# Attention's PE order: transpose groups between chunks of the coming scores, copies split anew

### What is the reference?

```python
HEAD_DIM, heads, kv_heads = 64, 8, 2
# context: 256 queries on 256 keys; latent: 1024 queries on 256 cached + 1024 own keys
def one_block(qblk):                     # 128 queries of each head
    s = jnp.einsum('bqkgd,bskd->bkgqs', qblk, k) * scale
    p = jax.nn.softmax(s, axis=-1)
    return jnp.einsum('bkgqs,bskd->bqkgd', p, v)
```

### Which lines change?

In turn i PE now goes: chunk 0 of the scores of i+1, group 4 of i-1, chunk 1 of the scores, group 0 of i, chunk 2 of the scores, group 1 of i, the products of i-1, groups 2 and 3 of i. ACT copies group 4 of i-1, groups 0 and 1 of i, then takes the exponentials of i+1. DVE takes the maxima of i+1, copies the output of i-1 and groups 2 and 3 of i, and then scales both heads of i+1. `uses`, the order in which the two banks are handed out, follows. The matmuls, their sizes and the tiles are the same. A context unit has one chunk and one group, and its order on PE stays as it was.

```diff
@@ -1061,12 +1061,17 @@
     tiles = [[(r, a) for r in range(2) for a in range(nk)] for _, _, _, nk in pairs]
     groups = [[tl[g:g + 4] for g in range(0, len(tl), 4)] for tl in tiles]
     gfirst = [sum(len(g) for g in groups[:i]) for i in range(N + 1)]
-    by_dve = [g >= 3 for gr in groups for g in range(len(gr))]
+    by_dve = [g in (2, 3) for gr in groups for g in range(len(gr))]
+    last = lambda i: [len(groups[i]) - 1] if i >= 0 and len(groups[i]) > 1 else []
     uses = []
-    for i in range(N):
-        late = len(groups[i]) - 1
-        uses += [("t", i, g) for g in range(max(1, late))] + ([("o", i - 1, 0)] if i else []) + ([("t", i, late)] if late else [])
-    uses.append(("o", N - 1, 0))
+    for i in range(N + 1):
+        uses += [("t", i - 1, g) for g in last(i - 1)]
+        if i < N:
+            uses += [("t", i, g) for g in range(min(2, len(groups[i])))]
+        if i:
+            uses.append(("o", i - 1, 0))
+        if i < N:
+            uses += [("t", i, g) for g in range(2, len(groups[i]) - 1)]
     at = {use: n for n, use in enumerate(uses)}
     with ExitStack() as ctx:
         sb, ps, sem = scope(nc, ctx, "att")
@@ -1134,18 +1139,25 @@
 
             for j in range(len(chunks[0])):
                 scores(0, j)
-            for i in range(N):
-                late = len(groups[i]) - 1
-                if i + 1 < N:
-                    for j in range(len(chunks[i + 1])):
-                        scores(i + 1, j)
-                for g in range(max(1, late)):
-                    transposes(i, g)
+            for i in range(N + 1):
+                coming = [j for j in range(len(chunks[i + 1]))] if i + 1 < N else []
+                for j in coming[0:1]:
+                    scores(i + 1, j)
+                for g in last(i - 1):
+                    transposes(i - 1, g)
+                for j in coming[1:2]:
+                    scores(i + 1, j)
+                if i < N:
+                    transposes(i, 0)
+                for j in coming[2:]:
+                    scores(i + 1, j)
+                if i < N and last(i):
+                    transposes(i, 1)
                 if i:
                     products(i - 1)
-                if late:
-                    transposes(i, late)
-            products(N - 1)
+                if i < N:
+                    for g in range(2, len(groups[i]) - 1):
+                        transposes(i, g)
 
         @block.scalar
         def _(act):
@@ -1158,18 +1170,25 @@
                     nc.scalar.activation(p[:, i % 2, r, 0:nk * P], s_ps[:, r, 0:nk * P], ACT.Exp, bias=nmax[:, 2 * i + r:2 * i + r + 1],
                                          accum_out=total[:, 2 * i + r:2 * i + r + 1]).then_inc(exped, 1)
 
+            def copy(i, g):
+                n = len(groups[i][g])
+                act.wait_ge(tr, gfirst[i] + g + 1)
+                nc.scalar.activation(pT[:, i % 2, 4 * g:4 * g + n, :].rearrange("p a c -> p (a c)"),
+                                     bank("t", i, g)[:, 0:n * P], ACT.Copy).then_inc(act_out, 1)
+
             exps(0)
             for i in range(N):
+                for g in last(i - 1):
+                    copy(i - 1, g)
                 if i >= 2:
                     act.wait_ge(pv, i - 1)
-                for g, group in enumerate(groups[i]):
-                    if by_dve[gfirst[i] + g]:
-                        continue
-                    act.wait_ge(tr, gfirst[i] + g + 1)
-                    nc.scalar.activation(pT[:, i % 2, 4 * g:4 * g + len(group), :].rearrange("p a c -> p (a c)"),
-                                         bank("t", i, g)[:, 0:len(group) * P], ACT.Copy).then_inc(act_out, 1)
+                copy(i, 0)
+                if last(i):
+                    copy(i, 1)
                 if i + 1 < N:
                     exps(i + 1)
+            for g in last(N - 1):
+                copy(N - 1, g)
 
         @block.vector
         def _(dve):
@@ -1207,13 +1226,12 @@
             for i in range(N):
                 if i + 1 < N:
                     maxes(i + 1)
+                if i:
+                    output(i - 1)
+                copy(i, 2)
                 copy(i, 3)
                 if i + 1 < N:
                     normalise(i + 1, 0)
-                if i:
-                    output(i - 1)
-                copy(i, 4)
-                if i + 1 < N:
                     normalise(i + 1, 1)
             output(N - 1)
```

### What did one profiled run look like?

The page is one execution under the profiler, slowest core; times in us unless marked ns, Lnnn a source line. Parts: engine busy times, 40 slices in busy tenths (PEclk is TensorE's granted clock), DMA queues, the critical chain, the costliest instruction groups (busy, mean ns, idle before and its releaser), DMA issues. The chain is left out here.

```text
span 3934.0 us, 55891 instructions
## 1 busy us (share of the span) xinstructions
PE 3694.5 (94%) x23427; PEld 2829.8 (72%) x23427; DVE 2174.8 (55%) x3334; ACT 1170.8 (30%) x2220; POOL 214.9 (5%) x253
## 2 busy tenths in 40 slices
PE   7997788999799999999899999999998799999998
PEld 3443556664388888888689999899854688888886
DVE  3327557764644444434278888888957444444434
ACT  3101125543311111111255555545534111111112
POOL 1010000000000000000000000000000000000000
PEclk9999889999899999999899999999999899999999
DMA  6341010004778988888511101110233588988886
GB/s 202 125 143 66 17 54 1 1 19 144 263 233 267 286 271 269 264 259 264 181 35 31 36 19 37 32 37 31 103 125 123 188 267 273 281 275 267 259 263 240
DMA packets 507081, 614.97 MB, mean 156 GB/s; under 512 B 16722, under 2 KB 466948, under 8 KB 501072
## 3 DMA queue, kind: packets, MB, share of 16 engines
q1 hardware_dynamic: 480432, 511.81, 40.5%
q0 software_dynamic: 23136, 88.96, 7.3%
q10 hardware_dynamic: 3264, 10.63, 0.7%
HBM read 558.20 MB, written 53.15 MB: 155 GB/s over the span
## 5 line engine op out<-in xcount | busy, mean ns | idle before, releaser
L1908 PE MATMUL moe_pgu<-step_hnT,expert_w 128*128 128x160 f32 x8192 | 1131.5, 300 | 4.8 <-DVE step_hnT L2048 3.1
L1908 PEld LDWEIGHTS moe_pgu<-step_hnT,expert_w 128*128 128x128 f32 x8192 | 1117.8, 191 | 18.1 <-issue 18.0
L2139 DVE TENSOR_TENSOR moe_hT<-moe_sg,moe_pgu 128x160 f32<-128x160 f32 x256 | 82.0, 321 | 694.7 <-PE moe_pgu L1908 669.7
L2448 PE MATMUL l_psm<-step_hnT,rec_w 128*128 128x256 f32 x1920 | 425.1, 381 | 1.6 <-ACT step_hnT L2653 1.6
L2448 PEld LDWEIGHTS l_psm<-step_hnT,rec_w 128*128 128x128 f32 x1920 | 363.1, 191 | 49.1 <-ACT step_hnT L2653 2.2
L1996 ACT ACTIVATE moe_sg<-moe_pgu 128x160 f32<-128x160 f32 x256 | 77.5, 303 | 1028.5 <-PE moe_pgu L1908 1022.9
L2452 PE MATMUL l_psm<-rec_w,step_hnT 128*128 128x256 f32 x1280 | 280.1, 380 | 0.0
L2452 PEld LDWEIGHTS l_psm<-rec_w,step_hnT 128*128 128x128 f32 x1280 | 242.0, 190 | 31.5
L462 PE MATMUL hin_psm<-step_hnT,hin_w 128*128 128x512 f32 (+1 forms) x576 | 215.8, 531 | 2.7 <-DVE step_hnT L566 2.7
L1879 PE MATMUL moe_pol<-moe_wT,moe_hS 128*64 128x512 f32 x720 | 210.9, 592 | 0.0
L462 PEld LDWEIGHTS hin_psm<-step_hnT,hin_w 128*128 128x128 f32 x576 | 109.4, 194 | 109.9 <-issue 87.2
(11 more groups left out here) (531 smaller groups left out, 5408.2 us busy)
## 6 DMA issues: line engine op xcount, KB each, us to landing
expert_w<-in_moe_w_gu SPq DMA_DIRECT2D x256, 1024.0 KB, 11.4
down_w<-in_moe_w_down SPq DMA_DIRECT2D x128, 1024.0 KB, 14.0
late_w<-in_mod_w POOLq DMA_DIRECT2D x24, 1024.0 KB, 5.2
rec_w<-in_r_w_in SPq DMA_DIRECT2D x40, 512.0 KB, 4.0
scratch_xm<-op_x ACTq DMA_DIRECT2D x20, 512.0 KB, 2.6
scratch_xn<-op_xn POOLq DMA_DIRECT2D x20, 512.0 KB, 5.4
mod_w<-in_mod_w SPq DMA_DIRECT2D x8, 1024.0 KB, 16.7
op_mod<-in_mod_w SPq DMA_DIRECT2D x8, 1024.0 KB, 8.1
```

The source lines that it names most:

```text
L1908: m = nc.tensor.matmul(pgu[2 * (f % 2) + part][:, :], w[j][:, k, (f % 2) * P:(f % 2 + 1) * P], ring[:, k, e % 8, :], start=(k == 0), stop= ...
L2139: nc.vector.tensor_tensor(hT[:, f, :], sg[:, f % 2, :], pgu[2 * (f % 2) + 1][:, :], ALU.mult).then_inc(multiplied, 1)
L2448: m = nc.tensor.matmul(pz[i % 3][:, 0:2 * P], parts[n // NZU][:, k, :], hnT[:, k, c0:c0 + 2 * P], start=(k == 0), stop=(k == KD - 1))
```

### How long did it take before?

| | before |
|---|---|
| median of three runs | 3933.51 us |
| profiled execution, own time | 3935.82 us |
| its span | 3934.0 us |
| mean granted TensorE clock | 0.972 |
| PE busy over the span | 3694.5 us (94%) |
| DVE busy | 2174.8 us (55%) |
| ACT busy | 1170.8 us (30%) |

### Faster or slower?

The kernel needs nearly the same time, 0.27% more.

The changed kernel takes 3946.05 us (median of ten runs, 3939.9 to 3951.05) against 3935.14 us for the kernel before in ten runs (3930.52 to 3940.04). The ratio is 1.0027, with a 95% interval of 1.0018 to 1.0037: slower by 10.9 us, where 17 us less was forecast.

A forecast was written before the change was run, and what follows sets the result against it. Attention was taken as bound by PE with waits in it: a turn falls from 8.24 to 7.65 us, 0.59 us less; 30 turns save 17 us, giving 3916.5 us, between 3909 and 3931 us.

The forecast's parts named there:

- 17 us less: Whole kernel: about 30 attention turns each 0.59 us shorter, none taken back by later stages, giving 3916.5 us.
- the ring: Attention: chain over scores, maxima, exponentials and the next scores; claimed to take 7.4 to 7.7 us a turn.
- Both waits of PE for banks still being copied: Latent turn: 0.36 us before groups 2 and 3, 0.40 us before the products; both, 0.76 us, should go.
- the 7.48 forecast: Latent turn: PE's own work, 7.48 us of 8.24 us, which the change was to leave alone.
- some cost for split scores: Latent turn: allowance for taking the scores apart, included in the 7.65 us forecast for a turn.
- The 4.6 us from chunk 2 to the next chunk of the second head: Two maxima of 1.486 us, the second head's exponential of 1.325 us and an estimated 0.3 us of handovers.
- The 2.8 us from there back to the end of chunk 2: PE, chunk 0 to chunk 2: 1.7 us of scores and two groups of 0.55 us, 2.8 us.
- The strongest way to slower: DVE scales late; with 1.8 us of handovers group 0 waits: 8.5 us a turn, 3941 us; slower's chance 0.06.
- About 30 turns at the full clock: Attention: about 30 turns run at clock 1.0, each gaining 0.59 us.
- the first ones, at 0.50: Attention's first one or two turns: at clock 0.50 PE is busy 19.25 of 20 us, so they gain little.
- 30 x 0.59 us: Attention: about 30 turns times 0.59 us saved a turn, put at 17 us in all.

### Why was the prediction wrong?

The main cause is that the scores of the coming unit are taken apart by transposes. That does two things. The added boundaries between small blocks cost PE about 0.7 us a turn. And the last chunk ends later, with the maxima, the exponentials and the next scores hanging from it: this ring now takes 8.41 us and sets the turn, which was 8.24 us. The blocks alone would have cost less than the 1.05 us of waits that they filled; blocks and ring wait together cost more.

The proof is in four runs. The changed kernel with all its scores in one block again takes 3925.39 us, 0.9969 times the kernel before (0.9958 to 0.9981), where the changed kernel is at 1.0027. The kernel before with nothing but two groups put between the chunks takes 3945.78 us, about as long as the whole change (3946.05 us). The changed kernel with the maxima over half the scores, which shortens the ring and nothing on PE, takes 7.96 us a turn: 0.45 us of the 8.41 us were the ring's wait, and the rest is PE's own work, up from about 7.2 us. The same edit left the kernel before at 8.24 us a turn.

Point by point:

- Both waits of PE for banks still being copied, 0.36 and 0.40 us, were to go: right, but for about 0.1 us ahead of group 3, and they were larger than forecast. By starts, groups 0 to 3 took 2.96 us in the kernel before (702.46 to 705.42 us), where a group alone takes 0.59 us and each further one in the block 0.44, 1.9 us: about 1.05 us were waits. PE's own work was thus nearer 7.2 us a turn than the 7.48 forecast.
- The change was to leave PE's work alone, with "some cost for split scores" inside a turn of 7.65 us, 0.17 us above 7.48: this is the first step that failed. With the ring's wait taken away by maxima over half the scores the changed kernel took 7.96 us a turn. The added work is 0.2 us for each of the two added blocks of scores (1.06 + 1.06 + 0.63 against 2.35 us), 0.15 us for each of the two added blocks of transposes, and about 0.1 us at group 3, which waits for the copy of the products' output. The Trainium skill, in TensorEngine Tiling (Array Packing), section Key Properties, says that changing the tiling mode drains TensorE. The scores use half the rows of the array and the transposes all of them, and by that rule each boundary added is such a change. The 0.35 us of one round trip, measured when two score blocks were joined (8.41 to 8.06 us a turn), agrees; no run parts a drain from other costs of a boundary.
- The ring was to take 7.4 to 7.7 us: this is the second step that failed, on PE's part of it. The 4.6 us from chunk 2 to the next chunk of the second head were right (4.49 measured). The 2.8 us from there back to the end of chunk 2, 1.7 us of scores and two groups of 0.55 us, measured 3.92. The groups took 0.59 us each, the scores 2.74 us (1.05, 1.06 and 0.63). 1.7 us is less than the 2.35 us of all three chunks in one block; it fits a second head that needs only half of chunk 0, as if the heads ran one after the other, but they run side by side. 4.49 + 3.92 = 8.41 us, the turn. Halving the maxima freed 0.45 us of it. The kernel before had slack there: with its maxima halved the exponentials started no earlier in the turn, since ACT's copies stand ahead of them.
- The strongest way to slower was to be DVE's scaling behind the copies, 8.5 us a turn: the side was right and the cause wrong. With one scaling moved ahead of the second copy the first head's scaled exponentials were ready 0.6 us earlier and the turn stayed at 8.41 us.
- About 30 turns at the full clock, while the first ones, at 0.50, gain little: the number of turns was right. But the stretch read for the first turns, 575 to 595 us, holds context units almost alone; latent scores begin at 593.7 us. The first three latent turns lost 2.5 us (23.97 to 26.43 us), with the granted clock down to 0.50 once more from 603.3 to 613.6 us. Every profiled kernel here with the scores taken apart shows such a fall and none with one block of scores does; why the clock falls stays open.
- The last two turns were put at nothing in the sum. They cost 2.4 us, since nothing stands between the last groups any more.

The sum for a turn: 8.24, less 1.05 of waits, plus 0.7 of blocks, plus 0.45 for the second head's wait, plus about 0.1 for group 3, is 8.44 us, against 8.41 measured. For attention in the profiled executions: 5.1 us in the 28 turns from the fourth latent one on, 2.0 at the end, 2.5 in the first three latent turns, less 1.9 in the context units, is 7.7 us of the 7.8 measured. The medians differ by 10.9 us, with an interval from 7 to 15 us. The shorter context units are seen in this one execution alone; without them attention would have grown by 9.7 us. The rest isn't attributed. (30 x 0.59 us is 17.7 us and not 17; that changes nothing here.)

### What carries over to other kernels?

Price a reordering by counting the boundaries between kinds of matmul, from start-to-start times in the old trace: here 0.35 us for one more round trip between half-row scores and full-row transposes, against about 0.5 us for each wait that it was to fill. What is put between the pieces of an operation that a reduction waits for lengthens the ring through the reduction; that wait, 0.45 us a turn, tipped the changed kernel from a gain to a loss. So put filler behind the last piece: with the scores in one block, and the products between the second and the third group, a turn took 7.83 us instead of 8.24. Write a ring down with both heads of a concurrent pair starting together, and compare it with the engine's own work before expecting waits simply to go. Look at the first and the last units by themselves, too: here the first three latent turns and the end cost 2.5 and 2.0 us, where 28 steady turns cost 5.1.

### What did the runs show of the hardware?

The scores of the two heads, on the upper and lower 64 rows, overlap on PE. In the kernel after the first head starts at 706.45 us and the second at 706.91, and the block ends 0.45 us later than an equal one in which both start together (1.51 against 1.06 us). A narrow look at the first 0.2 us of chunk 0 in the kernel before shows two of them started, and one in the kernel after while the second head waits:

```profile
708.34 0.70 PE L1104 MATMUL att_s_ps<-l0a_kT,l0a_qT 64*128 64x512 f32 x2
```

```profile
706.45 0.69 PE L1109 MATMUL att_s_ps<-l0a_kT,l0a_qT 64*128 64x512 f32 x1
```

The Trainium skill, in TensorEngine Tiling (Array Packing), section Key Properties, says that different tiles can load weights and multiply in parallel; these starts agree.

The step between transposes inside a block was 0.11 us (eight in 1.02 us against four in 0.59), while each shows as 0.27 us long. With gaps hidden in this way, 50.00 of 50 us busy held less work (430 matmuls) than 45.47 of 50 before (436), at the granted clock of 1.00, 2.4 GHz, in both.

PE's granted clock can fall again soon after it has risen. In the kernel after PE was busy for 9.71 of 13.60 us at 1.00 (589.7 to 603.3 us), with one wait of 2.50 us in it; then the clock was 0.50 for 10.3 us, in which the first two chunks of a unit took 5.04 us (602.63 to 607.67) where they had taken 2.37 us at 1.00 (595.88 to 598.25). In the kernel before PE was busy for 6.10 of the first 8.00 us at 1.00 (596 to 604 us), with no wait over 1.69 us, and the clock stayed.
